# Dense products without a reader at four seams of a hybrid attention and MoE layer

**Trace summary.** The page is one execution under the profiler, slowest core; times in us unless marked ns, Lnnn a source line. Parts: engine busy times, 40 slices in busy tenths (PEclk is TensorE's granted clock), DMA queues, the critical chain, the costliest instruction groups (busy, mean ns, idle before and its releaser), DMA issues.

```text
span 966.8 us, 14869 instructions
## 1 busy us (share of the span) xinstructions
PE 844.7 (87%) x5375; PEld 724.7 (75%) x5375; DVE 447.3 (46%) x1203; ACT 330.1 (34%) x805; POOL 142.1 (15%) x187
## 2 busy tenths in 40 slices
PE   4999999999798988989999799999579999999600
PEld 3999999999666766768888688888466777777400
DVE  4731111110256666554444436555528444455367
ACT  5531111111356566544444334322112222222222
POOL 0000000000032130012321000000133433343100
PEclk9999999999789999965555599999679999999955
DMA  8301411321512010050000312111489999982195
GB/s 263 98 24 45 136 45 55 77 66 60 111 38 58 18 49 1 2 218 1 1 1 1 157 64 87 66 66 55 153 318 405 379 338 328 347 313 82 56 381 194
DMA packets 68851, 124.62 MB, mean 129 GB/s; under 512 B 21787, under 2 KB 41075, under 8 KB 68787
## 3 DMA queue, kind: packets, MB, share of 16 engines
q1 hardware_dynamic: 59571, 105.91, 31.8%
q0 software_dynamic: 9216, 17.85, 5.0%
HBM read 108.72 MB, written 30.73 MB: 144 GB/s over the span
## 4 chain that ended last, share of the span: by engine, by line
PE 76%; DVE 8%; DMA 7%; ACT 5%; issue 2%; SPq 1%; POOLq 0%; DVEq 0%; ACTq 0%
PE ps L1588 28%; PE ps L1909 11%; PE ps L1793 7%; PE ps L1915 5%; PE ps L1694 4%; PE ps L1769 3%; PE ps L1678 3%; PE ps L1780 3%; PE ps L1902 3%; DMA work<-c_rows 2%; ACT big L861 2%; PE ps L1709 2%; DMA work<-in_w_in 2%; PE ps L1848 2%; DVE big L1194 1%
## 5 line engine op out<-in xcount | busy, mean ns | idle before, releaser
L1588 PE MATMUL ps<-xh,wg_lo 128*128 128x384 f32 (+1 forms) x288 | 94.7, 329 | 0.0
L1588 PE MATMUL ps<-xh,wg_hi 128*128 128x384 f32 (+1 forms) x288 | 93.9, 326 | 0.0
L1588 PE MATMUL ps<-xl,wg_hi 128*128 128x384 f32 (+1 forms) x288 | 93.9, 326 | 0.0
L1909 PEld LDWEIGHTS ps<-fox,work 128*128 128x128 f32 x320 | 60.6, 190 | 19.5 <-issue 12.3
L1909 PE MATMUL ps<-fox,work 128*128 128x256 f32 x320 | 72.5, 379 | 2.1 <-DVE work L1486 2.1
L1486 DVE COPY work<-ps 128x512 f32<-128x512 f32 x32 | 22.1, 692 | 91.4 <-PE ps L1902 91.3
L1793 PE MATMUL ps<-swa,big 128*128 128x64 f32 x256 | 64.3, 426 | 0.0
L1694 PE MATMUL ps<-cf,big 128*128 128x128 f32 x312 | 49.5, 285 | 16.2 <-ACT big L861 14.5
L1793 PEld LDWEIGHTS ps<-swa,big 128*128 128x128 f32 x256 | 57.9, 327 | 6.1 <-issue 5.2
L1588 PE MATMUL ps<-w_out_h,oTl 128*128 128x512 f32 x144 | 58.5, 407 | 1.5 <-DVE oTl L1329 1.5
L861 ACT ACTIVATE big<-big,nm 128x384 f32<-128x384 f32 (+7 forms) x72 | 54.1, 753 | 11.2 <-DVE nm L1194 10.8
(11 more groups left out here) (307 smaller groups left out, 1954.3 us busy)
## 6 DMA issues: line engine op xcount, KB each, us to landing
fox<-in_w_gate SPq DMA_DIRECT2D x20, 512.0 KB, 4.9
fox<-in_w_up SPq DMA_DIRECT2D x20, 512.0 KB, 12.2
fox<-in_w_down SPq DMA_DIRECT2D x20, 512.0 KB, 12.4
fox<-y_rows SPq DMA_DIRECT2D x16, 512.0 KB, 6.9
work<-in_w_in SPq DMA_DIRECT2D x6, 1024.0 KB, 5.7
h_rows<-big SPq DMA_DIRECT2D x9, 512.0 KB, 2.6
work<-in_x_prompt SPq DMA_DIRECT2D x8, 512.0 KB, 4.7
fox<-in_w_out SPq DMA_DIRECT2D x1, 4096.0 KB, 13.3
```

The costliest lines, as they stand in the source:

```text
L1588: mm = pe.matmul(out, xs[a](c), ws[b](c), start=(c + k == 0), stop=(c == C - 1 and k == 2))
L1909: mm = pe.matmul(bank[2 + u][:, 0:2 * FE].rearrange("p (m f) -> p m f", m=2), hgT[u][:, c, :], wv[:, c, :, :], start=(c == 0), stop=(c == ...
```

**Timings so far.**

| what | value |
|---|---|
| median of three runs | 967.64 us |
| profiled execution, its own time | 968.69 us |
| span of the profile | 966.8 us |
| TensorE matmul busy | 844.7 us (87%) |
| VectorE busy | 447.3 us (46%) |
| ScalarE busy | 330.1 us (34%) |
| share of TensorE in the chain that ended last | 76% |

**Task.**

```python
q_a, k_a, v_a, lf, q_b, k_b, v_b = project(x, g_mix_norm, w_in, b_forget)   # RMSNorm, one projection
o_a = fox_prompt(q_a, k_a, v_a, lf)      # 8 heads, causal, bias c_q - c_k of cumulated log-forget gates
o_b = swa_prompt(q_b, k_b, v_b, sinks)   # 8 query / 2 kv heads, window of 2 past chunks of 64 and the own
x = x + concat(rmsnorm(o_a), rmsnorm(o_b)) @ w_out
x = x + hier_moe(rmsnorm(x), ...)        # top-1 of 4 groups, top-2 of its 8 experts, gated MLP
y = rmsnorm(x)

def sink_attention(q, k, v, bias, sinks):
    sc = einsum('...qhgd,...shd->...hgqs', q, k) * SCALE + bias     # bias: -slope * |t - s|
    m = maximum(max(sc, -1), sink)
    e = exp(sc - m[..., None])
    pr = e / (sum(e, -1, keepdims=True) + exp(sink - m)[..., None])
    return einsum('...hgqs,...shd->...qhgd', pr, v)
```

**Modification.** A helper `dense(count, b)` issues `count` bf16 matmuls of 128x128 by 128x384 on constants into PSUM bank `b`, where nobody reads the result before the bank is written anew. They wait for nothing and signal nothing. It is called between instructions that TensorE had, 107 products in all.

```diff
+            def dense(count, b):
+                for _ in range(count):
+                    pe.matmul(bank[b][:, 0:3 * P], identb, cb[:, 0:3 * P], start=True, stop=True, skip_group_check=True)
...
             fqk(0)
+            dense(16, 7)
             for n in range(NF):
                 fturn(n, 0)
                 if n + 1 < NF:
                     fqk(n + 1)
+                if n == 0:
+                    dense(4, 7)
...
+            dense(2, 3)
             fback(NF - 2)
             fpv(NF - 1)
+            dense(3, 3)
             fback(NF - 1)
+            dense(4, 3)
             pe.wait_ge(s["o_done"], NF)
...
                 mm.then_inc(s["s_T"], 1)
+            dense(5, 3)
...
             sqk(0)
+            dense(3, 3)
             sqk(1)
             for n in range(NW):
                 g, i = n // NT, n % NT
+                if n < 4:
+                    dense(3, 7)
                 strans(n)
...
             spv(NW - 1)
+            dense(26, 7)
...
             transpose_o(0, 0)
+            dense(8, 7)
             pe.wait_ge(s["wo_lo_set"], C)
...
             pe.matmul(bank[7][:, 0:NE], onesb, maskb[:, (NT - 1) * NE:NT * NE], start=False, stop=True).then_inc(s["r_mm"], 1)
+            dense(24, 5)
```

**After the run.** New time over old: 0.9375, so faster.

The changed kernel takes 906.92 us (median of four runs, 905.8 to 910.64), against 968.11 us before (four runs): a ratio of 0.9375, with a 95% interval of 0.9346 to 0.9405. That is 61.2 us less, with 107 matmuls more.

What follows compares the result with a forecast made beforehand. It took the sliding window at the full clock to be bound by the round through three engines; gains of 51 us less 2 to 3 of cost gave about 919 us, 8 times in 10 between 898 and 952.

Steps and rivals of the forecast that it cites:

- the clock, not the work: Sliding window: TensorE is busy without a gap at the half clock; if the clock stays full, its 112 us become 56.
- The rival: Sliding window, mostly products 64 columns wide, cannot hold the clock: about 969 us; chance of same 0.08, slower 0.10.
- The step that failed: Sliding window at full clock: TensorE's 56 us need 70, bound by the round through three engines, saving 42 us.
- the round through the three engines: Sliding window: claimed to bind once TensorE's 112 us became 56, so that the stage needs 70 us.
- the 14 us of gaps: Sliding window at the full clock: TensorE's 56 us of work were to need 70 us.
- the 0.8: Sliding window: TensorE's assumed busy share at the full clock, by which 56 us of work need 70 us.
- The ends of the stage: Ends of the sliding window, some 15 us at the half clock: about 5 us more gained.
- The start of the output projection: First output projection, which took 7.29 us where a later one took 5.46: 1.8 us gained.
- the start of the experts: Seam at the experts: 1 to 2 us gained.
- The cost of 2 to 3 us for products that stick out: All 107 added products take some 18 us, nearly all inside waits; about 2 us may stick out, 2 to 3 charged.
- The start of the forgetting attention: The 10 us from 262 to 272 at the half clock: perhaps 2 to 3 us gained.

**Why the prediction was right, and where it was off.**

The main cause: the sliding-window attention ran at TensorE's lower clock for 135.4 us, because the engine had been half idle at the passage to it, and with that passage filled the same work runs at the full clock in 80.2 us. With the 29 products of this passage alone the kernel took 913.42 us, which is 54.6 of the 61.2 us gained.

- That the clock, not the work, set the stage's length was right. A burst of 24 products in the middle of this stage of the kernel before, nothing else, raised the granted clock from 0.50 to 1.00; turns of 3.69 us became turns of 2.03 us, and the kernel took 936.0 us. A pause put into the changed kernel, which left TensorE busy 2.07 of 4 us, threw the clock back to 0.50 for the rest of the stage, and the kernel took 947.03 us.
- The rival, that the sliding window cannot hold the full clock, fell: in both of these runs the undisturbed turns kept whichever level they were given, at the lower one for 72 us and more. The hold at the entry may have little margin, though: without the 12 products inside the first four turns one execution of five lost the clock there and took 960.9 us, the others 904 to 908.
- The Trainium skill, in "TensorE: Matmul & The Clock Gate", section "What's actually happening", says that the throttled clock is the default and that activity releases it. The burst agrees: the granted clock went from 0.50 to 1.00 during it. It also ties the clock to how busy the engine has lately been; here the busy time of the profile does not tell, as 112.0 us busy of 112.0 stayed at 0.50, and the measurement decides.
- The step that failed is what bounds the stage at the full clock. The prediction let TensorE's work halve, from 112 to 56 us, and then took the round through the three engines to bind, with TensorE busy about 0.8 of the time, so that the turns would take 70. Measured, TensorE still bound them, without a gap (56.00 of 56.00 us busy, VectorE 44.07, ScalarE 44.51): 112 us are 112 / 3.69 = 30.4 turns, and at 2.03 us they take 62. So two sizes were off and partly cancel, which is luck: the 14 us of gaps never came, but at the doubled clock the turns ran only 3.69 / 2.03 = 1.82 times as fast (6 us more than half). The balance is 8 us of the 12 between the predicted 919 and the measured 906.92. No row gives the 0.8: the stretch of the other attention named beside it was busy 1.30 of 2.00 us, a share of 0.65. That attention makes the scores only one turn ahead, the sliding window two; that this is what closes the gaps was not tried.
- The ends of the stage gave 4.8 us (55.2 less the 50.4 of these turns), with 5 predicted. The start of the output projection gave 2.3 us, predicted 1.8; the start of the experts 3.0, predicted 1 to 2. The cost of 2 to 3 us for products that stick out is partly there: the chain of after holds 2.2 us of the 12 products in the first four turns, inside the 55.2, yet leaving them out did not make the kernel measurably faster (904.45 to 908.0 us where the clock held). The prediction's own terms for the gain (42, 5, 2 to 3, 1.8 and 1 to 2 us) add up to 51.8 to 53.8 us, not to the 51 that it went on with.
- The start of the forgetting attention gave 3.2 - 0.3 = 2.9 us by its fifth turn, predicted 2 to 3, but in these two traces all of it was gone before the sliding window began, which started 1.1 us later than before. A pause in that attention had grown from 0.27 to 3.05 us, and the clock fell to the lower level behind it for a few us: ahead of this place the turns ran 3.2 us earlier than before, behind it 1.0 us later (last section). The prediction did not have this. Whether the kernel is faster without the 20 products at the start of that attention was not tried.
- The last 2.0 us, a shorter store at the end, look like a matter of these two traces and not of the change: from the last scatter to the end of the span the six traces take 51.0 to 51.1 us in four and 53.1 and 53.3 in two, and the kernel with the burst alone, which is the kernel before from there on, is among the four.

**What to carry to other kernels.**

Read the granted clock stage by stage beside the busy share: a stage that is busy throughout at the lower level may owe that level to a pause ahead of it, and dense products without a reader at that place can win it back: 29 of them were worth 54.6 us of 968 here. To find out whether a stage can hold the full clock, put one burst into its middle and look at the turns behind it. Price the full-clock stage from its own turns, not from the gaps of another stage, and do not count on half: 3.69 us became 2.03.

**What the runs showed of the hardware.**

The same turns hold either level of the clock. At 0.50 they leave TensorE no gap and still do not raise it, over 112 us; at 1.00 they keep it to the end of the stage. Ahead of the fall in the pause TensorE was busy 2.07 of 4 us; the rise came during a burst of 24 dense products.

Once in the forgetting attention TensorE waits for nothing that the profile shows. Before, and after:

```profile
317.27 0.82 PE L1709 MATMUL ps<-big,fox 128*64 128x128 f32 x10 [0.27 <-issue]
```

```profile
315.02 0.49 PE L1683 MATMUL ps<-kh,q_l 64*128 64x256 f32 x2 [3.05 <-issue]
```

The wait is in the timelines of all six traces. Without the 20 products at the start of that attention it is 0.27, 0.82 and 0.73 us, with them 3.05, 2.50 and 1.96 us. It does not stand at one place of the program: without them it falls into a product with the values, with them into the scores ahead of that product. It stands at one place of TensorE's count: 2101 matmuls lie ahead of it in each of the first three traces, and 2103, the dense ones included, in each of the others. And in each trace a packet of 16 KB on the DMA queue for instructions starts 2.2 to 2.4 us before the wait ends, at 315.04 us before and at 312.62 us after. So it looks as if TensorE waits there for the next block of its instructions. No run tried this, and what starts the packet is open; it is no set time, as the wait ends at 313.55 us in one trace and at 319.47 us in another.

At the three long waits the clock fell, and it came back by itself within the next turns; at the three short ones it stayed at 1.00. The changed kernel around its wait (us, busy us by engine, granted clock, DMA share, GB/s):

```profile
312.00:316.00 4.00, 0.98 (x6) 0.63 (x6) 0.00 (x0) 0.00 (x0) 0.00 (x0) 0.89 0.07 19
316.00:320.00 4.00, 4.00 (x34) 3.30 (x32) 2.75 (x8) 2.55 (x7) 2.26 (x2) 0.68 0.01 4
```

From 320 us on the clock is 1.00 again, so the turns of the forgetting attention regained the full clock where those of the sliding window did not.
